# Normalizations in a two-block transformer kernel: squares by halves and by tiles, root table loaded ahead, FFN input scaled and split from the bank

**Profiler page.** The page is one execution under the profiler, slowest core; times in us unless marked ns, Lnnn a source line. Parts: engine busy times, 40 slices in busy tenths (PEclk is TensorE's granted clock), DMA queues, the critical chain, the costliest instruction groups (busy, mean ns, idle before and its releaser), DMA issues.

```text
span 2008.8 us, 28684 instructions
## 1 busy us (share of the span) xinstructions
PE 1777.6 (88%) x10624; PEld 1580.8 (79%) x10624; DVE 1335.7 (66%) x1445; ACT 1051.0 (52%) x1025; POOL 0.2 (0%) x4
## 2 busy tenths in 40 slices
PE   4789799969788899959989889489999999999995
PEld 4778599969677799858888788468888888888884
DVE  3886544446874544445443446579999999999995
ACT  3445344435262433433332543268888888888883
POOL 0000000000000000000000000000000000000000
PEclk9888899988887899978987899689999999999998
DMA  5232155542231355534321043248898898888883
GB/s 214 86 125 105 43 187 184 182 175 85 92 119 42 128 187 188 188 112 147 126 86 64 19 168 126 100 163 329 333 341 327 334 342 327 334 340 328 334 341 109
DMA packets 53562, 379.77 MB, mean 189 GB/s; under 512 B 6081, under 2 KB 6257, under 8 KB 8177
## 3 DMA queue, kind: packets, MB, share of 16 engines
q1 hardware_dynamic: 52096, 374.78, 50.6%
q10 hardware_dynamic: 1392, 3.97, 0.6%
HBM read 377.68 MB, written 1.05 MB: 189 GB/s over the span
## 4 chain that ended last, share of the span: by engine, by line
PE 63%; DVE 5%; ACT 3%; issue 2%; DVEq 0%; ACTq 0%
PE banks L572 17%; PE banks L574 17%; PE banks L573 17%; PE banks L1060 3%; PE banks L678 2%; PE banks L652 2%; PE banks L1077 1%; PE banks L664 1%; ACT arena L1162 1%; PE banks L623 1%; DVE arena L1473 1%; ACT arena L1172 1%; ACT nat L1126 1%; DVE x L1473 1%; ACT w_hi L1115 0%
## 5 line engine op out<-in xcount | busy, mean ns | idle before, releaser
L1473 DVE TENSOR_TENSOR w_lo<-raw,w_hi 128x2048 fp32r<-128x2048 f32 x301 | 688.1, 2292 | 252.8 <-ACT w_hi L1115 215.6
L1115 ACT ACTIVATE w_hi<-raw 128x2048 fp32r<-128x2048 f32 x146 | 279.1, 1911 | 409.1 <-PE banks L574 389.1
L572 PE MATMUL banks<-w_hi,xT_hi 128*128 128x256 f32 (+2 forms) x1040 | 344.4, 331 | 14.5 <-DVE arena L1756 5.4
L574 PE MATMUL banks<-w_lo,xT_hi 128*128 128x256 f32 (+2 forms) x1040 | 339.3, 326 | 0.0
L573 PE MATMUL banks<-w_hi,xT_lo 128*128 128x256 f32 (+2 forms) x1024 | 332.5, 325 | 0.0
L1405 ACT ACTIVATE w_hi<-raw 128x2048 fp32r<-128x2048 f32 x155 | 295.4, 1918 | 56.1 <-PE banks L574 54.8
L572 PE MATMUL banks<-xT_hi,w_hi 128*128 128x256 f32 x968 | 281.1, 290 | 2.7 <-DVE xT_lo L1473 2.7
L573 PE MATMUL banks<-xT_hi,w_lo 128*128 128x256 f32 x968 | 278.5, 288 | 0.0
L574 PE MATMUL banks<-xT_lo,w_hi 128*128 128x256 f32 x968 | 278.3, 288 | 0.0
L572 PEld LDWEIGHTS banks<-w_hi,xT_hi 128*128 128x128 f32 x1040 | 205.3, 197 | 31.6 <-issue 11.2
L574 PEld LDWEIGHTS banks<-w_lo,xT_hi 128*128 128x128 f32 x1040 | 204.3, 196 | 14.7
(11 more groups left out here) (279 smaller groups left out, 2379.8 us busy)
## 6 DMA issues: line engine op xcount, KB each, us to landing
raw<-in_stream SPq DMA_DIRECT2D x301, 1024.0 KB, 4.8
xT<-in_stream SPq DMA_DIRECT2D x52, 1024.0 KB, 4.8
lc<-in_lc ACTq DMA_DIRECT2D x3, 570.5 KB, 3.9
cc<-in_cc SPq DMA_DIRECT2D x1, 1249.0 KB, 9.0
x<-in_x SPq DMA_DIRECT2D x1, 1024.0 KB, 4.8
out<-nat SPq DMA_DIRECT2D x1, 1024.0 KB, 4.0
lrow<-in_lrow ACTq DMA_DIRECT2D x3, 288.0 KB, 5.1
arena<-in_masks SPq DMA_DIRECT2D x1, 512.0 KB, 13.2
```

Of the source, the lines that this page charges most:

```text
L572: pe.matmul(out, stat[0], mov[0], start=first, stop=False)
L574: return pe.matmul(out, stat[0], mov[1], start=False, stop=last)
L1115: act.activation(w_hi[:, s, :], raw[:, s, :], ACT.Copy).then_inc(hi_ready, 1)
L1473: return dve.tensor_tensor(out, a_, b_, op)
```

**Timings so far.**

| what | value |
|---|---|
| time, median of 3 runs (lowest to highest) | 2011.39 us (2010.05 to 2012.58) |
| the profiled execution: its time, its span | 2010.58 us, 2008.8 us |
| granted PE clock, mean over the span | 0.918 of full speed |
| busy PE, PEld, DVE, ACT | 88%, 79%, 66%, 52% of the span |
| the chain that ended last: PE, DVE, ACT | 63%, 5%, 3% of the span |
| idle PE ahead of the transposes of L623 | 90.5 us in all, 74.1 of it until DVE wrote `nat` (L1496) |

**Task.**

```
def rmsnorm(x, g):
    y = x * rsqrt(mean(x * x, axis=-1) + 1e-6)
    return y * g

for l in range(2):
    h = rmsnorm(x, attn_norm[l])
    x = x + mixers(h @ w_in[l]) @ w_out[l]
    h = rmsnorm(x, ffn_norm[l])
    x = x + (silu(h @ w_gate[l]) * (h @ w_up[l])) @ w_down[l]
x = rmsnorm(x, final_norm)
h = rmsnorm(x, g_mix);  x = x + mixers_2(h) @ w_out_2
h = rmsnorm(x, g_ffn);  x = x + experts(h)
return rmsnorm(x, g_final)
```

**Modification.** The normalization is cut in halves of 512 columns and in the two tiles. ACT first runs a dummy root (`table`), then squares half 0 of each tile and half 1 of each tile as the additions come in; the sum of half 0 becomes, on DVE (`norm_bias`), the bias of the root, whose input is the sum of half 1. Root, reciprocal and scaling go tile by tile, and PE transposes tile 0 of the first bank ahead of tile 1. The additions behind the FFN and the experts take the banks in the order 0, 2, 1, 3, each as its matmuls end; in front of an FFN the second output half is added tile by tile. Ahead of the FFN, ACT multiplies the gain on its way from the bank to the high part (`gain_hi`), DVE takes the low part from the bank (`gain_lo`), and a dummy Silu stands behind the root. The gain of the last normalization is multiplied in the scaling.

```diff
+            def table(func):
+                act.activation(table_dummy, eps_t, func)
-            def norm(l, n):            # ACT
-                act.wait_ge(x_ready, l * 2 + n + 1)
-                for t in range(TT):
-                    ins = act.activation(nat[:, t, :], x[:, t, :], ACT.Square, accum_out=sumsq[:, t:t + 1])
-                then(ins)
-                act.activation(rms[:, 0:TT], sumsq[:, 0:TT], ACT.Sqrt, bias=eps_t[:, 0:1],
-                               scale=1.0 / D).then_inc(rms_ready, 1)
+            def norm(no, part):
+                table(ACT.Sqrt)
+                for h in range(2):
+                    for t in range(TT):
+                        part(h, t)
+                        cs = slice(h * 512, h * 512 + 512)
+                        act.activation(nat[:, t, cs], x[:, t, cs], ACT.Square,
+                                       accum_out=sumsq[:, 2 * h + t:2 * h + t + 1]).then_inc(squared, 1)
+                        if h:
+                            if t == 0:
+                                act.wait_ge(bias_ready, no + 1)
+                            act.wait_ge(squared, 4 * no + 3 + t)
+                            act.activation(rms[:, t:t + 1], sumsq[:, 2 + t:3 + t], ACT.Sqrt, bias=half_bias[:, t:t + 1],
+                                           scale=1.0 / D).then_inc(rms_ready, 1)
+            def gain_hi(l):
...
+                    src = wait_filled(act, l, f"fT{g}")
+                    for c in range(2):
+                        k = 2 * g + c
+                        ins = act.activation(xT_hi[:, k, :], src[:, c * SEQ:(c + 1) * SEQ], ACT.Identity,
+                                             scale=gain[:, k:k + 1])
...
-                norm(l, 1)             # ACT, ahead of the FFN
+                norm(l * 2 + 1, lambda h, t: wait_emptied(act, l, f"w{2 + h}_{t}"))
+                table(ACT.Silu)
                 ahead(l, 17)
-                split_hi(l, [f"fT{g}" for g in range(4)], 8)
+                gain_hi(l)
...
-            norm(l, 2)                 # ACT, ahead of the experts, behind its last ahead()
+            norm(2 * LAYERS + 2, lambda h, t: wait_emptied(act, l, f"w{2 * h + 1}"))
...
+            def norm_bias(no):         # DVE
+                dve.wait_ge(squared, 4 * no + 2)
+                dve.tensor_scalar(half_bias, sumsq[:, 0:TT], 1.0 / D, EPS, ALU.mult, ALU.add).then_inc(bias_ready, 1)
-            def norm(l, n):
-                dve.wait_ge(rms_ready, l * 2 + n + 1)
-                then(dve.reciprocal(rstd, rms))
+            def norm(no, scaled, gain=None):
                 for t in range(TT):
-                    ins = dve.tensor_scalar(nat[:, t, :], x[:, t, :], rstd[:, t:t + 1], None, ALU.mult)
-                    if t == 0:
-                        then(ins)
-                return ins
+                    dve.wait_ge(rms_ready, 2 * no + t + 1)
+                    then(dve.reciprocal(rstd[:, t:t + 1], rms[:, t:t + 1]))
+                    if gain is None:
+                        ins = dve.tensor_scalar(nat[:, t, :], x[:, t, :], rstd[:, t:t + 1], None, ALU.mult)
+                    else:
+                        ins = dve.scalar_tensor_tensor(nat[:, t, :], x[:, t, :], rstd[:, t:t + 1], gain, ALU.mult,
+                                                       ALU.mult)
+                    scaled(t, ins)
+            def gain_lo(l):
...
+                    for c in range(2):
+                        k = 2 * g + c
+                        ins = dve.scalar_tensor_tensor(xT_lo[:, k, :], src[:, c * SEQ:(c + 1) * SEQ], gain[:, k:k + 1],
+                                                       xT_hi[:, k, :].bitcast(F32), ALU.mult, ALU.subtract)
...
                 for t in range(TT):    # add_out
+                    if i == 3 and t == 0:
+                        dve.wait_ge(once("last_out_tile0_done"), l + 1)
...
                     if i < 3:          # residual, ahead of the experts
                         low(l, i0 + i + SLOTS)
-                for name in names[-2:]:
-                    wait_emptied(dve, l, name)
-                dve.sem_inc(x_ready, 1)
+                    if i == 2:
+                        norm_bias(2 * LAYERS + 2)
...
-                for b in range(4):     # add_output
+                for n, b in enumerate((0, 2, 1, 3)):
                     t, half = b // 2, b % 2
+                    done(n)
+                    if n == 3:
+                        norm_bias(no)
                     xs_ = x[:, t, half * 512:(half + 1) * 512]
                     empty(l, f"acc{b}", tt(xs_, bank[b][:, :], xs_, ALU.add))
...
                 low(l, 19)             # DVE, ahead of the FFN
+                norm_bias(l * 2 + 1)
                 add_out(l, 3)
...
-            add_output(l, lambda: dve.wait_ge(once("experts_done"), 1))
-            norm(l, 3).then_inc(once("normed_last"), 1)
-            dve.wait_ge(once("normed_last"), 1)
+            add_output(l, lambda n: dve.wait_ge(once("experts_done"), n + 1), 2 * LAYERS + 3)
             dve.wait_ge(const_in, 16 * 4)
-            for t in range(TT):
-                tt(nat[:, t, :], nat[:, t, :], row[:, :], ALU.mult).then_inc(once("output_ready"), 1)
-                dve.wait_ge(once("output_ready"), t + 1)
+            norm(2 * LAYERS + 3, lambda t, ins: ins.then_inc(once("output_ready"), 1), row[:, :])
```

More of the change, by code:

```diff
@@ L244, in build_program @@
         wait_carrier = tiny(1)
-        eps_t, sumsq, rms, rstd = tiny(1), tiny(TT), tiny(TT), tiny(TT)
+        eps_t, sumsq, rms, rstd = tiny(1), tiny(2 * TT), tiny(TT), tiny(TT)
+        half_bias, table_dummy = tiny(TT), tiny(1)
         neg_max = tiny(2 * 8)
@@ L350, in build_program @@
         x_ready, rms_ready, normed = sem("x_ready"), sem("rms_ready"), sem("normed_ready")
+        squared, bias_ready = sem("x_half_squared"), sem("rms_bias_ready")
         x_in, tables_in, masks_in = sem("x_landed"), sem("tables_landed"), sem("masks_landed")
@@ L614, in cols_piece, with transposes @@
                 return w
-            def transposes(l, names, src, per=2):
+            def transposes(l, names, src, per=2, norm_no=None):
                 for g, name in enumerate(names):
                     out = wait_empty(pe, l, name)
-                    for c in range(per):
-                        for t in range(TT):
+                    for t in range(TT):
+                        if norm_no is not None and g == 0:
+                            pe.wait_ge(normed, 2 * norm_no + t + 1)
+                        for c in range(per):
                             o = (g * per + c) * P
@@ L637, in out_piece @@
                                     (w[0][:, k * 512:(k + 1) * 512], w[1][:, k * 512:(k + 1) * 512]), k == 0, k == 3)
+                    if i == 3 and t == 0:
+                        ins.then_inc(once("last_out_tile0_done"), 1)
                 ins.then_inc(released, 1)
@@ L698, in down @@
                     pe.wait_ge(act_ready, l * UNITS1 + u + 1)
-                    for b in range(4):
+                    for b in (0, 2, 1, 3):
                         t, half = b // 2, b % 2
@@ L706, in down @@
                                         first and c == 0, last and c == 1)
+                        if last and b != 3:
+                            ins.then_inc(once("sum_bank_done"), 1)
                     ins.then_inc(released, 1)
@@ L724, in _ @@
             with pe.Fori(0, LAYERS) as l:
-                pe.wait_ge(normed, l * 2 + 1)
-                transposes(l, [f"hT{g}" for g in range(4)], nat)
+                transposes(l, [f"hT{g}" for g in range(4)], nat, norm_no=l * 2)
                 out = wait_empty(pe, l, "small")
@@ L901, in _ @@
                 out_piece(l, 3)
-                pe.wait_ge(normed, l * 2 + 2)
-                transposes(l, [f"fT{g}" for g in range(4)], nat)
+                transposes(l, [f"fT{g}" for g in range(4)], nat, norm_no=l * 2 + 1)
                 ffn(l, P_FFN, UNITS1)
             l = LAYERS
-            pe.wait_ge(normed, 2 * LAYERS + 1)
-            transposes(l, [f"hT{g}" for g in range(4)], nat)
+            transposes(l, [f"hT{g}" for g in range(4)], nat, norm_no=2 * LAYERS)
             def projection(p):
@@ L984, in _ @@
                 rows_piece(l, P_OUT2 + i, f"w{i}", after=None if i else 10)
-            pe.wait_ge(normed, 2 * LAYERS + 2)
-            transposes(l, [f"fT{g}" for g in range(4)], nat)
+            transposes(l, [f"fT{g}" for g in range(4)], nat, norm_no=2 * LAYERS + 1)
             pe.wait_ge(once("router_input_ready"), 1)
@@ L1061, in put_back @@
                                         start=first and n == 0, stop=last and n == 1)
-                return ins
+                    if last:
+                        ins.then_inc(once("experts_done"), 1)
             def turn(s):
@@ L1097, in _ @@
             down_slot(WORK - 1, WORK, 0)
-            put_back(WORK - 1, last=True).then_inc(once("experts_done"), 1)
+            put_back(WORK - 1, last=True)
         @block.scalar
```

(104 more changed lines are left out.)

**Outcome.** The changed kernel takes 1995.26 us (median of 4 runs, 1992.38 to 1997.66) against 2011.99. The profiled execution took 1992.38 us with a span of 1990.6 (before 2010.58 and 2008.8), so the two profiles differ by 18.2 us.

A forecast was written before the change was run, and what follows sets the result against it. It took a serial chain as the bound: no matrix work starts until normalized x is transposed. Terms 9.4 + 7.4 + 6.8 - 0.9 + 0.2 = 22.9 us, less perhaps 1 for small waits, gave 1989.5 us, range 1984 to 1996.

The forecast's parts named there:

- small waits: Across the kernel: waits added by splitting the work were expected to take back perhaps 1 us of the summed gain.
- The end: From 1993.17 to 2004.38: additions under the last matmuls, no table load, merged row gain; about 6.8 of 11.2 us go.
- The norm ahead of the experts: Before the experts: ScalarE converts weights until 1270.91, VectorE waits for first halves before its last addition; 0.9 us more.
- The FFNs: Ahead of both FFNs: second tile ready earlier, last low half near 242.8 instead of 247.5; 4.7 us twice, 9.4.
- The layer ends: At both layer ends: table load, part of squares, tile overlap give about 3.7 us each, 7.4; later includes double normalization.
- The start: At the kernel's start: a gain of 0.2 us.
- The strongest way to end slower: At all eight norms: halves' fixed costs and new cross-engine waits lose 1 us each, 2019 us; chance of slower 0.02.

**Why the prediction was right, and where it was not.**

**The main cause.** The change shortened serial chains that nothing overlaps: additions into x, squares, root, scaling, transposes, gain, high and low part. Summed over the places where a normalization feeds the next stage the profile is 16.6 us shorter, of 18.2 between the two profiled executions and 17.3 by the timed runs; a second profile of the changed kernel gives 16.6 again, of 20.3. That a shorter chain shows in full where nothing follows is seen by changing the last normalization alone: its chain became 7.1 us shorter and the profiled execution 8.3, all between the first 209 us, which were 1.0 us shorter without an edit, and that chain being unmoved to 0.2 us. In the timed runs of that kernel it does not stand out: five took 2002.3 to 2005.5 us and five 2013.3 to 2015.7, and the median of 2009.4 is not clear of the kernel before (ratio 0.9971 to 1.0011). So the shorter chains are shown, and that they make up the timed gain of the whole change is the sum of the stretches in the profiles, not the result of a timed run with one of them.

The prediction added up 22.9 us, less one for small waits, and came to 1989.5. The direction and the mechanism were right. Against those 21.9 the profile's 16.6 lack 5.3 us, at the FFNs, at the first layer end and at the start, so that the time, 1995.3, came out near the slow end of the range, 1996, and two of the four runs, at 1997.3 and 1997.7, beyond it.

**The end: 6.8 us predicted, 6.8 measured.** The chain from the last matmul to the output's DMA issue went from 11.24 to 4.46 us. Additions start as each bank ends, the table load lies under the last matmuls (1.3 us of it, as the kernel with only the early load showed), and the gain is merged into the scaling.

**The norm ahead of the experts: 0.9 us loss predicted, 0.7 measured.** ScalarE finishes a weight conversion only when the first halves could long have been squared; the table load and two half squares follow, and VectorE has to wait for them before its last addition.

**The FFNs: 4.7 us each predicted, 2.4 and 3.0 measured** (3.0 at both in a second profile). The step that failed was that VectorE, rid of its separate gain multiplication, would end its last low half near 242.8 instead of 247.5, and that these 4.7 us would all reach the time. Measured from the last output matmul, the last low half came 3.8 us earlier, after 11.1 us instead of 14.9: the step left out who empties the banks. With the gain multiplied on the way to the high part, a bank of transposed values comes free only after the low part, the last step. The third and fourth groups of transposes then wait for the first low parts, and PE stands for 2.4 and 3.1 us in the two layers. With the old split put back and the rest of the change kept, the wait fell to 0.34 us, the last low half came after 10.6 us although VectorE had its multiplication again, and the first Silu came 14.9 us after the last output matmul in both layers, against 18.9 before and 15.8 to 16.5 with the change: this part of the change costs 0.9 to 1.6 us in each layer.

Of those 3.8 us another 1.4 in the first layer and 0.8 in the second are lost between the end of the last low half and the first Silu, since the first matmuls there run at 0.41 us each instead of 0.28: in the first layer the granted clock is 0.50 from 243.09 to 246.43, the lower of TensorE's two levels (1.2 and 2.4 GHz), and 0.99 behind. The wait for the banks alone is not the cause, since with the old split put back the clock was 0.50 over the first FFN matmuls too; before the change the clock was 0.51 during the transposes and 1.00 from the first FFN matmul on. The prediction took no account of the clock.

**The layer ends: "about 3.7 each" predicted, 1.7 and 4.5 measured.** Of the 1.7 only 0.7 lie in the normalization, up to the first gain multiplication; the other 1.0 is that of 51 unedited matmuls behind it, 7.39 us at a granted clock of 0.79 instead of 8.42 at 0.68. At this first layer end the step that failed was to count only data. The root of tile 0 was ready at 441.8, yet VectorE took the reciprocal at 445.04, 3.43 us after its last addition, at the jump back to the top of its layer loop. Before, ScalarE's squares and table load took longer than that (4.05 us), and hid it; with the table load alone taken out of the way, VectorE stood 3.80 us there and the gain multiplication came only 0.2 us earlier. With VectorE's loop written out the reciprocal came 0.19 us after the last addition, and the way from the first addition to the gain multiplication took 6.0 us instead of 9.25. The Trainium skill ("Runtime: NRT & Kernel Launch", section "Instruction fetch mechanics") says that a taken branch whose target lies outside the current two pages of instructions forces a DMA fetch before execution goes on; the trace agrees in kind, with 3.43 us at this jump, but does not show that a fetch is the cause: its queue of instructions carried three packets in that gap, without the engine that they were for, and two at the same place with the loop written out, where VectorE did not stand. At the second layer end the loop is left, nothing jumps back, and the double normalization gave 4.5.

**The start: 0.2 us gain predicted, 1.1 us loss measured.** VectorE computes the half bias only after it has copied the masks, whose transfer ended its wait at 15.54; ScalarE waits for that bias, and its first weight conversion begins at 17.61 instead of 14.15. The prediction's term of 0.2 us for the start had no row behind it.

**The table load.** Loading the root table ahead is worth 1.3 us at each FFN, before the second block and at the end, and 0.2 at the first layer end, 5.4 of the 16.6 us, as the kernel with only that change showed; a second load between squares and root cost 1.5 us with its dummy activation. The Trainium skill ("ScalarE: Activation LUTs", section "What ACT_TABLE_LOAD costs") states 1283 ns for the load, where this case agrees, and a drain of about 1380 ns more for every switch; here the squares' last record ended at 236.43, the load ran from 236.44 to 237.72 and the root began at 237.74, so no such drain lies on this chain, and the measurement decides.

**The strongest way to end slower** was that the halves' fixed costs recur at all eight norms. They did so at two, ahead of the experts and at the start.

**What stays open.** Stretches without any edit moved by several us with the granted clock: the second block's attention took 373.7 us before and 373.7 again with the last normalization alone changed, 369.3 and 368.0 in two profiles of the changed kernel, 368.1 with the early table load alone, 377.5 with VectorE's loop written out and 385.5 with a doubled table load. With the early table load alone the time was 2016.9, 0.3% slower than before, although its relays were shorter in the profile, whose own execution took 2001.3. Each kernel's clock pattern nearly repeats between profiles of like schedules, yet executions of one kernel differ by up to 17 us. What makes an execution fall to 0.909 to 0.913 was not found, since the trace holds one execution of each; so how much of the 17.3 us the clock gave or took in the timed runs is not settled beyond the net of 1.6 us in one profile of the changed kernel and 3.7 in the other.

**What to carry to other kernels.**

Count a relay between engines hop by hop, and for each hop ask also when a buffer comes free and whether a loop jumps back there: a shorter chain uncovers what the longer one hid. When an operation is moved from the engine that empties a bank to a later one, the producer of the next bank waits for the later one. Judge a change of a few us by the stretch it edits, with the granted clock beside every total, since the clock of unedited stages moved by more than most edits here.

**What the runs showed of the hardware that was not expected.**

- The same program at two clocks: with the last normalization alone changed, five executions took 2002.3 to 2005.5 us at a mean granted clock of 0.916 to 0.920 and five 2013.3 to 2015.7 at 0.909 to 0.913.
- The clock of a stage differs between kernels that differ only elsewhere: one attention stage of 2,410 matmuls took 365.2 us (clock 0.93, with the old FFN split put back) to 385.5 us (0.86, with the table load doubled).
- At the jump back of its layer loop VectorE stood for 3.43 us in which it waited for no data (3.80 in the kernel before with the table load alone moved); leaving the loop cost at most 0.4.
- Squaring 1,024 columns took 1.04 us, 512 columns 0.61: cutting a tile in halves adds about 0.2 us of ScalarE time for each tile, and pays only where the first half is hidden.
